# Expert units of two 64-place experts: the weights become the stationary operand, in 64-column strips, and the turn of the hidden values goes

## The edit

A pair's gate and up products hold the weights stationary, 64 columns at a time in the two column halves of the array, and each expert's 64 places stream. The hidden values then come out with features on the partitions, as the down product wants them, so the turn, its copy and their semaphores go. The looped pass changes in the same way.

```diff
-                def two_strips(out, x, tiles):
-                    for c in range(KC):
+                def two_experts(out, x, tiles):
+                    rows = shaped(out, (2, 2, H))
+                    for h in range(2):
                         for g in range(2):
-                            last = mm(out[64 * g:64 * g + 64], x[:, c, 64 * g:64 * g + 64], m8(tiles[g])[:, c, :],
-                                      start=(c == 0), stop=(c == KC - 1))
-                            if c == KC - 1:
+                            for c in range(KC):
+                                for half in range(2):
+                                    a = P * h + H * half
+                                    last = mm(rows[HALVES[half], h, g, :], m8(tiles[g])[:, c, a:a + H],
+                                              x[:, c, H * g:H * g + H], start=(c == 0), stop=(c == KC - 1))
+                            if h == 1:
                                 last.then_inc(sem("moe_used"), 1)
-                def turn_hidden(par):
-                    for c in range(2):
-                        last = nc.tensor.transpose(bank[2][:, P * c:P * c + P], mhid[par][:, P * c:P * c + P], ident)
-                    return last
...
                                 last = mm(bank[first_bank + h][64 * g:64 * g + 64, :],
-                                          mhidT[par][:, P * c + 64 * g:P * c + 64 * g + 64],
+                                          mhid[par][:, P * c + 64 * g:P * c + 64 * g + 64],
...
-                    if is_wide(q):
-                        pe.wait_ge(sem("moe_hid"), u + 1)
-                    else:
-                        pe.wait_ge(sem("moe_hidT"), narrow_at[(q, i)] + 1)
+                    pe.wait_ge(sem("moe_hid"), u + 1)
...
-                        if not is_wide(q):
-                            pe.wait_ge(sem("moe_hid"), m + 1)
-                            turn_hidden(m % 2).then_inc(sem("moe_turned"), 1)
...
-                        if not is_wide(q):
-                            act.wait_ge(sem("moe_turned"), narrow_at[(q, i)] + 1)
-                            af(mhidT[m % 2], bank[2][:, 0:TW], ACT.Copy).then_inc(sem("moe_hidT"), 1)
```

More of the change, by code:

```diff
@@ L301, in build_program @@
         cut = carver(hT[:, :, :].rearrange("p c n -> p (c n)"), KC * TOK)
-        mhid, mhidT, msig = ([cut(TW) for _ in range(2)] for _ in range(3))
+        mhid, msig = ([cut(TW) for _ in range(2)] for _ in range(2))
         cut = carver(cst, CST["spare"][0] + MOE_TABLES, CST["lv0T0"][0])
@@ L408, in build_program @@
         unit_at = {u: n for n, u in enumerate(UNITS)}
-        narrow_at = {u: n for n, u in enumerate([u for u in UNITS if not is_wide(u[0])])}
         def wait_used(eng, q, i, k):
@@ L1309, in gate_or_up @@
                     else:
-                        two_strips(out, xg[XG[q]], tiles)
+                        two_experts(out, xg[XG[q]], tiles)
                 def gate(q, i):
@@ L1395, in looped_pass @@
                     pe.wait_ge(sem("moe_loop_taken"), j * 2 + 1)
-                    two_strips(bank[0][:, 0:TW], x, loop_tiles(0, 0, j))
-                    two_strips(bank[0][:, TW:2 * TW], x, loop_tiles(0, 1, j))
+                    two_experts(bank[0][:, 0:TW], x, loop_tiles(0, 0, j))
+                    two_experts(bank[0][:, TW:2 * TW], x, loop_tiles(0, 1, j))
                     for i in range(N):
@@ L1402, in looped_pass @@
                                 pe.wait_ge(sem("moe_loop_hid"), j * N + i)
-                            two_strips(out[:, 0:TW], x, loop_tiles(i + 1, 0, j))
+                            two_experts(out[:, 0:TW], x, loop_tiles(i + 1, 0, j))
+                        if i + 1 < N:
+                            two_experts(out[:, TW:2 * TW], x, loop_tiles(i + 1, 1, j))
                         pe.wait_ge(sem("moe_loop_hid"), j * N + (i + 1))
[L1405 to L1408, removed]
                         down_narrow(LOOP_YBANK, par, loop_tiles(i, 2, j), i == 0, i == N - 1)
@@ L1681, in looped_pass @@
                     for i in range(N):
-                        act.wait_ge(sem("moe_loop_turned"), j * N + (i + 1))
-                        af(mhidT[i % 2], bank[2][:, 0:TW], ACT.Copy).then_inc(sem("moe_loop_hidT"), 1)
                         if i + 1 < N:
```

## What the kernel has to compute

```python
def _moe_ffn(h, P, i):
    xt = h.reshape(B * T, D)                       # 256 x 1024
    logits = (xt @ P['moe_router'][i]).astype(F32)
    top_v, top_i = lax.top_k(logits, TOP_K)        # TOP_K = 2, N_EXPERTS = 8
    ...
    for e in range(N_EXPERTS):
        y = (jax.nn.silu(xt @ P['moe_w_gate'][i, e]) * (xt @ P['moe_w_up'][i, e])) @ P['moe_w_down'][i, e]
        out = out + gates[:, e:e + 1] * y
```

## The kernel as it stood

| what | value |
|---|---|
| median of two runs | 1863.8 us |
| the profiled execution: its time, its span | 1860.7 us, 1858.9 us |
| TensorE matmul busy, weight loads busy | 1769.2 us (95%), 1368.5 us (74%) |
| instructions in the profile | 36365 |
| bytes on the two instruction queues | 2.06 and 0.20 MB |
| expert tiles loaded | 336 of 1024.0 KB, 22.0 us from issue to landing |
| granted TensorE clock, mean | 0.983 |

### Profiler output for the unedited kernel

How to read it: one execution, slowest core, us unless ns; L and a number is a source line. 1 busy time by engine, 2 the same in 40 slices (tenths; PEclk the granted TensorE clock), 3 DMA queues, 4 the chain that set the end, 5 groups by cost and what they waited for, 6 DMA issues and landing times.

```text
span 1858.9 us, 36365 instructions
## 1 busy us (share of the span) xinstructions
PE 1769.2 (95%) x16334; PEld 1368.5 (74%) x16334; DVE 559.5 (30%) x1388; ACT 233.8 (13%) x501; POOL 11.6 (1%) x24
## 2 busy tenths in 40 slices
PE   6998899999999999989998999999999999899896
PEld 3876688888888788878888888767676666556653
DVE  1244531259991324444234210110011010001103
ACT  0121131020000232213103000000000000000002
POOL 0000000000000000000000000000000000000000
PEclk9999999999999999999998999999999999999998
DMA  9434433357863433211356999999999999999894
GB/s 385 172 109 161 175 124 138 115 219 299 323 267 142 174 117 114 92 50 47 121 231 250 363 419 420 419 421 421 421 420 422 421 420 420 421 421 419 338 421 185
DMA packets 73755, 511.80 MB, mean 275 GB/s; under 512 B 9346, under 2 KB 10818, under 8 KB 12036
## 3 DMA queue, kind: packets, MB, share of 16 engines
q1 hardware_dynamic: 72964, 508.88, 68.1%
q0 software_dynamic: 640, 0.66, 0.1%
HBM read 507.80 MB, written 1.70 MB: 274 GB/s over the span
## 4 chain that ended last, share of the span: by engine, by line
PE 56%; DMA 4%; DVE 1%; SPq 1%; issue 0%; ACT 0%; DVEq 0%; ACTq 0%
PE bank L631 15%; PE bank L1244 11%; PE bank L1236 7%; PE bank L1286 5%; PE bank L1258 5%; DMA area<-in_moe 4%; PE bank L1013 3%; PE bank L1269 2%; PE bank L1297 1%; SPq L553 1%; PE bank L855 1%; PE bank L839 1%; PE bank L815 0%; PE bank L1251 0%; PE bank L845 0%
## 5 line engine op out<-in xcount | busy, mean ns | idle before, releaser
L631 PE MATMUL bank<-hT,area 128*128 128x256 f32 (+1 forms) x2080 | 463.4, 383 | 5.3 <-DVE hT L1730 5.3
L631 PEld LDWEIGHTS bank<-hT,area 128*128 128x128 f32 (+1 forms) x2080 | 393.6, 191 | 68.1 <-issue 10.9
L1244 PE MATMUL bank<-area,mixer 128*64 128x256 f32 x2240 | 252.4, 380 | 11.6 <-DMA area<-in_moe 10.5
L1725 DVE TENSOR_TENSOR hT<-hT,bank 128x256 f32<-128x256 f32 (+1 forms) x154 | 61.1, 397 | 610.3 <-ACT hT L1645 534.7
L1244 PEld LDWEIGHTS bank<-area,mixer 128*64 128x64 f32 x2240 | 163.5, 137 | 102.4 <-issue 33.2
L1236 PEld LDWEIGHTS bank<-mixer,area 128*64 128x64 f32 x3584 | 150.1, 137 | 18.0 <-issue 17.1
L1236 PE MATMUL bank<-mixer,area 128*64 128x96 f32 x3584 | 158.0, 247 | 0.6 <-ACT mixer L1634 0.6
L1286 PE MATMUL bank<-area,hT 128*64 128x512 f32 x560 | 126.9, 595 | 2.3 <-DMA area<-in_moe 2.3
L631 PEld LDWEIGHTS bank<-mixer,area 128*128 128x128 f32 x896 | 103.3, 192 | 6.3 <-issue 6.2
L631 PE MATMUL bank<-mixer,area 128*128 128x128 f32 x896 | 104.7, 275 | 0.0
L1258 PE MATMUL bank<-area,hT 128*128 128x512 f32 (+1 forms) x224 | 103.0, 603 | 0.0
(11 more groups left out here) (325 smaller groups left out, 1454.7 us busy)
## 6 DMA issues: line engine op xcount, KB each, us to landing
area<-in_moe SPq DMA_DIRECT2D x336, 1024.0 KB, 22.0
area<-in_mix SPq DMA_DIRECT2D x62, 1024.0 KB, 5.0
area<-in_ada SPq DMA_DIRECT2D x48, 1024.0 KB, 6.3
area<-in_dense SPq DMA_DIRECT2D x33, 1024.0 KB, 8.3
cst<-in_cst SPq DMA_DIRECT2D x1, 2237.5 KB, 19.7
xT<-in_xT SPq DMA_DIRECT2D x1, 1024.0 KB, 16.3
out_yT<-xT SPq DMA_DIRECT2D x4, 256.0 KB, 2.2
mixer<-in_wbB SPq DMA_DIRECT2D x2, 256.0 KB
```

The lines of the kernel that those rows point to most:

```text
L631: last = mm(out, a, b, start=(n == 0), stop=(n == len(pairs) - 1), **kw)
L1244: last = mm(out[64 * g:64 * g + 64], x[:, c, 64 * g:64 * g + 64], m8(tiles[g])[:, c, :], start=(c == 0), stop=(c == KC - 1))
L1725: mul = lambda o, a, b: v.tensor_tensor(o, a, b, ALU.mult)
```

## A guess before measuring

It took tile transfers at 421 GB/s and TensorE as level in the expert stage; 6 to 14 us more TensorE work, mostly absorbed by 9 us of slack, and 2 us of instruction fetch gave plus 2 us: 1866 us, between 1852 and 1888.

## Measured

Change in run time: +2.9%.

The change made the kernel slower: 1915.6 us (two runs, 1913.5 to 1917.7) against 1863.8 us, a ratio of 1.0288 with a 95% interval of 1.0254 to 1.0322. The span of the profiled execution went from 1858.9 to 1915.9 us, by 57.0 us.

A forecast was written before the change was run, and what follows sets the result against it.

The forecast's parts named there:

- the term for instructions: Whole kernel: about 13,400 more instructions, some 0.8 MB more to fetch, cost 2 us at 421 GB/s.
- The length of a product: Pair's gate or up product on TensorE: 3.75 to 3.9 us with 128 records, against 3.45 before.
- the form's own price: Expert stage, TensorE, turn taken off: net 0.2 to 0.5 us per static unit, 6 to 14 us for 28.
- The slack: Expert stage: about 9 us of TensorE idle time set by the transfers, taking most of the 6 to 14 us.
- The belief that the end would stay with the tile transfers: Expert stage and loop: TensorE work below the slack should not move the end; the loop ends on a landing tile.
- The way to the other side: Stationary strips held to 41 ns a record, 5.28 us a product, some 87 us added; slower by over 2%: 0.12.

## Afterwards

### Why the prediction was wrong

The forecast was next to no change, 1866 us between 1852 and 1888; it came out at 1915.6, slower by 2.9%.

The main cause: TensorE ran out of instructions. The new form puts 128 matmuls and 128 weight loads into a product that had 32 and 32, so a product uses up one 16 KB block of instructions in 3.73 us, while behind the full tile transfers the blocks came about 6 us apart. The trace shows 49.5 us of idle time that no semaphore and no tile explains, in 39 stalls, at whole multiples of about 254 instructions, and each ends 1.2 to 1.6 us after an instruction transfer has ended. Cutting the old matmuls into as many instructions, with nothing else of the change, gave 48.7 us of such stalls and 1932.2 us; cutting them half as far gave none and 1863.7 us; the changed kernel with its tile transfers lightened to a quarter kept 2.8 us of stalls and took 1855.2 us.

The step that failed is the term for instructions. The forecast had about 13,400 more of them, "some 0.8 MB more to fetch, 2 us at 421 GB/s". The number was right (13,258, 0.86 MB). The price was wrong, because it was taken as bytes over a bandwidth, when it is a question of how soon the next block follows: measured, 49.5 us of stalls. Why the next block comes so late while the tiles are loaded stays open: the transfer itself took about 1.0 us either way. The Trainium skill, "Runtime: NRT & Kernel Launch", section "Instruction fetch mechanics", says that instructions are refilled in blocks of 16 KiB, 256 instructions, the next one during the present one, and that the cost of crossing a block is mostly hidden. The size agrees with the trace (52 more transfers for 13,258 more instructions, 255 each); the hiding does not, once the tile transfers fill the queues.

The length of a product was right: forecast 3.75 to 3.9 us from a smaller product of the same form, measured 3.73, with 3.88 for the second of two that something else parts. So was the size of the form's own price: the forecast had 6 to 14 us for the 28 static units and 1 to 3 for the seven of the loop, the turn already taken off. With the tile transfers of both kernels lightened to a quarter, where instructions come nearly in time, the changed kernel took 1855.2 us and the kernel before 1848.4; from the first product of a pair to the last down product the difference was 10.7 us, some 8 without the stalls that are left.

The slack was there, and was used up: the forecast saw about 9 us in which TensorE waited for tiles; 12.8 us of such waits stood in the kernel before, and none after. It was too small for 49.5 us of stalls and 19.7 us of busy time. The belief that the end would stay with the tile transfers failed for that reason: between 1200 and 1540 us they fell from 421 to 393 GB/s, and tiles landed 8.9 us after their issue instead of 22.0.

The way to the other side was named wrongly: strips held to the 41 ns a record of a product that streams 96 columns, and an end near 1930 us. The records ran at 29 ns (3.73 us for 128); only the supply held them. That 1930 lies near the measured 1915.6 is luck, and its sum was off besides: 28 units of two products, 1.83 us longer each, add 102 us and not 87, which would end near 1945.

### What to carry to other kernels

When a change multiplies the instructions of an engine, price them by rate: instructions in a row, against the time from one 16 KB block (255 or so) to the next. Read that time from the instruction queue's transfers while the data transfers run, not in an idle stretch: here 5 to 6 us while the tile transfers filled the queues, down to 3.5 us when they were cut to a quarter. Check the mean over a whole stretch as well as the spacing: putting a product of few instructions between two of many took the idle time from 12.6 to 1.8 us in the stretch where the mean demand was below the supply, and did nothing where it was above (17.0 us against 16.0).

### What the runs showed of the hardware

The stall for want of instructions appears in the profile as "issue", in the middle of a run of equal matmuls, and says nothing of its cause. Two things do: its distance from the other stalls, counted in instructions (multiples of 254 or so), and the instruction transfer that ends 1.2 to 1.6 us before TensorE starts again.

While the tile transfers filled the queues at some 400 GB/s, TensorE, which uses up a block in 3.73 us in such a product, started again 5.2 to 7.1 us apart at stalls that followed each other by one block. From 1200 to 1540 us the changed kernel used one block in some 8.5 us on the mean (5067 matmuls and 5065 weight loads in 340 us), and still it stalled: what TensorE had ahead did not last for two products in a row, 512 instructions.

A stall can cost twice. In the loop of the changed kernel the granted clock fell to half, 1.2 GHz, three times for 3.4 us (from 1805.3, 1818.9 and 1846.2 us), each within 1.5 us of the end of a stall of 2 to 3 us. With the old matmuls cut into four it did so as well, after stalls of 2.2, 2.1 and 2.0 us (from 1147.3, 1208.8 and 1427.2 us). Other stalls as long were not followed by a fall (2.27 us from 1111.0 us in the changed kernel), and what decides, the traces don't show. One of the windows, and the chain's rows at those places (L1247 is the gate or up product, L1284 the down product of the loop):

```profile
1805.30:1808.70 3.40, 3.40 (x72) 3.40 (x69) 0.00 (x0) 0.00 (x0) 0.00 (x0) 0.50 1.02 429
```

```profile
1802.90 2.09 issue
1804.99 5.50 PE bank L1247 x127
...
1818.11 5.35 PE bank L1284 x16
...
1832.73 3.49 PE bank L1284 x16
...
1846.23 5.14 PE bank L1284 x16
```

A product took 5.50 us instead of 3.73, two down products 5.35 and 5.14 instead of about 3.46: some 5 us of the 19.7 us of busy time. Most of the rest is, by estimate, the records' own length less the turns (29 against 27 ns for 64 columns; some 8 us with the tile transfers lightened) and the end of the last record at each stall, which counts as busy (a record lasts 0.22 us where one follows another after 29 ns: 39 times 0.19 is some 7 us).
